# Choice rows fetched to 128 partitions, retention queries decayed on VectorE and the end of attention reordered, in a one-core decoder layer

## The chip, the cores and the metric

The kernel runs on one core of one Trainium2 chip. The metric is the device time of one execution in microseconds; the time of a kernel is the median over its runs. Engines are called PE (TensorE), DVE (VectorE), ACT (ScalarE), POOL (GpSimd) and SP (SyncE), as in the profile.

## The reference, cut to what matters

One decoder layer for 512 prompt tokens and 32 sample tokens (8 sequences of 4), model width 1024, all in float32:

```python
rq, rk, rv, rg, mq, mk, mv, ga, gb = split(x @ w_in)          # 7 groups of 512 columns, 2 gates of 1024
o_r = retention(rq, rk, rv)                                   # 4 heads of 128, chunks of 128, decays gamma_h**i
#     inside a chunk: q_dec = q * gamma_h**(i + 1) meets the state
o_r = silu(rg) * groupnorm(o_r) * gn_g                        # mean and variance over each head's 128 columns
o_m = moba_attention(mq, mk, mv)                              # 8 heads of 64, blocks of 256
merged = sigmoid(ga) * (o_r @ w_br_ret) + sigmoid(gb) * (o_m @ w_br_moba)
x1 = layer_norm(ALPHA * x + merged @ w_out)
# every token chooses 2 of 32 experts (best group of 4, then its best 2 experts)
y = layer_norm(ALPHA * x1 + sum over both choices of weight * expert(x1))
```

The outputs are y for prompt and samples, the new keys and values, and the retention states.

## The kernel before

Every large product is three products: an operand is split into a high part (rounded to a shorter float32 format) and a low part (the rest), and high*high, low*high and high*low are added in PSUM. A weight tile of 128 x 1024 comes into one of four ring buffers (`w_ring`); DVE makes its high part with a cast (L1432) and its low part with a subtraction (L1434) while PE works on the tile before.

The program is written by hand for each engine, with semaphores between them; each engine's queue runs strictly in its written order. The stages are:

1. **Projections.** 28 weight tiles, four for each of the seven groups, each giving 128 output columns for all 544 tokens (PE, L707 to L709, into two PSUM banks of 272 tokens each; even and odd tiles use different banks). The groups' order is the list `MK, RK, RV, RG, MV, MQ, RQ`. ACT evacuates the last two groups (L1139) into `fm`, where features lie on partitions. After the projections POOL multiplies the four heads of RQ by their decay in place (L1363, four instructions of 128 x 512, constant `qdec`), and PE waits for that (`s_qd`) before the retention scores.
2. **Attention.** A hand-written list `ORDER` (L436 on) gives the order in which all engines walk through scores (S), inversions of softmax sums (R), transposes of the probabilities (T), products (O), and a few single steps: `N` (group norm of the retention output: `std` is the square root on ACT, `rows` the scaling on DVE), `W` (splitting a gate weight tile) and `G` (a gate tile's matmuls). `turned(p)` transposes the probabilities of head pair p: PE transposes, ACT copies (L1172). `inv(p)` is DVE's multiplication by the inverse sums (L1505), which the transposes wait for. POOL's `mask_samples(g)` (L1351, L1354) spreads the samples' keys and values for a group of heads; DVE folds the result into the state (L1494).
3. **End of attention.** After the list PE transposes the five tiles of normed retention rows (128 tokens each, the last one 32 samples) into a PSUM bank, ACT copies their high part (L1212), DVE makes the low part (L1611); tile t + 1 waits for the low part of tile t - 1. Before that DVE norms the rows: 16 instructions (L1570) and four multiplications by the gate (L1572).
4. **Gates and branches.** 24 weight tiles (`TILES`): gate tiles a and b (ACT applies the sigmoid, L1204) and branch tiles r. Gate tile 0 is inside `ORDER`, the others follow the transposes of the retention rows. The split of tile m + 1 runs beside the matmuls of tile m; two buffers, `m % 2`.
5. **w_out, layer norm, router, routing.** ACT also casts a triangular constant (`earlier`, L1216), which routing needs.
6. **Experts.** 16 pairs of experts; their weights stream into 11 buffers, and results go by indirect DMA to `token_rows` in DRAM, 2 x 544 rows of 1024 floats: row c * 544 + t is choice c of token t.
7. **Tail.** SP waits until all expert rows are stored, then issues ten DMAs that bring the choice rows back (L675 to L684): for each tile t of 128 tokens and each choice c one DMA of 128 rows (512 KB) into `picked`. `picked` keeps a choice on 64 partitions: choice 0 on partitions 0 to 63, choice 1 on 64 to 127, and each partition holds two rows side by side (g = 0, 1: token g * 64 + p). PE then adds both choices with a folding matrix (L1098, the samples L1095), DVE and ACT norm (L1887 and after), POOL or DVE scales, SP stores.

The picks read, in the code:

```python
for c in range(2):
    rows = rows_d[c * T + t * P:c * T + t * P + r]
    if t < 4:
        sp.dma_start(picked[c * CAP:(c + 1) * CAP, t], rows.rearrange("(g p) n -> p g n", g=2)
                     ).then_inc(s_yg[t], 16)
```

with T = 544, P = 128, CAP = 64. PE waits for 32 on `s_yg[t]`.

Of the kernel before, what the change touches and what calls it, by code (L numbers as in the profile page):

```python
# [63 lines left out]
MK, RK, RV, RG, MV, MQ, RQ = range(7)  # L64
# [4 lines left out]
       ("cmask", RH * P), ("qdec", RH * P), ("room", 6 * P), ("kdec", RH * 4), ("sdecay", RH * NS), ("qdec_s", RH * NS), ("kdec_s", RH),  # L69
# [11 lines left out]
def constants():  # L81
# [17 lines left out]
    put("qdec", P, np.tile(np.stack([np.exp(g * (p + 1)) for g in lg], 0)[None], (P, 1, 1)))  # L99
# [49 lines left out]
def hybrid_step(nc, xT_d, x_d, w_tiles, w_out_d, w_router, b_router, b_merge, gn_g, ln1_g, ln1_b, ln2_g, ln2_b,  # L149
# [3 lines left out]
    with ExitStack() as ctx:  # L153
# [49 lines left out]
        oh_lo, oh_hi = under(0, [("slot_in_pair", [P, 2 * TT, P]), ("pair_of_slot", [P, 2 * TT, EVEN])])  # L203
        sel_t, = under(4096, [("selected", [P, TT, NE])])
# [22 lines left out]
        xg = [work[:, 0:1024], work[:, 1024:2048], w_ring[:, 3, :], work[:, 7168:8192]]  # L227
        cst = sb("cst", [P, NCONST])
# [4 lines left out]
        w_hi, w_lo = [w_hi0, w_hi1], [w_lo0, w_lo1]  # L233
# [44 lines left out]
        past_f = sb("past_f", [P, COLS])  # L278
        row_i = sb("row_i", [P, COLS], I32)
        row_o = sb("row_o", [P, 1], I32)  # L280
        earlier = sb("earlier", [P, 2 * P], F32R)
# [40 lines left out]
        s_qd = sem("retention_queries_decayed")  # L322
# [8 lines left out]
        s_rg = sem("rg_gated")  # L331
        dve_c = sem("dve_chain")
# [103 lines left out]
        def skv(g):  # L436
# [9 lines left out]
                 + [("N", ("rows",))] + turned(3) + O("sel", 1) + [("G", (0,))] + O("pv", 3))  # L446
# [38 lines left out]
        for _n in range(KD):  # L485
            TILES += [("r", _n)] + ([("a", _n + 2), ("b", _n + 2)] if _n + 2 < KD else [])
        TILE_AT = {"a": [28 + n for n in range(KD)], "b": [36 + 2 * n for n in range(KD)],
                   "r": [37 + 2 * n for n in range(KD)]}
        M_OF = {tile: m for m, tile in enumerate(TILES)}
# [13 lines left out]
        def _(sp):  # L503
# [194 lines left out]
        def _(pe):  # L698
# [58 lines left out]
            def scores(jb):  # L757
# [13 lines left out]
                elif jb[0] == "ret":  # L771
                    h = jb[1]
                    pe.wait_ge(s_qd, 1)
# [103 lines left out]
            def gate(m):  # L877
                kind, n = TILES[m]
                pe.wait_ge(s_spl, m + 1)
                if m < 2:  # L880
                    pe.wait_ge(s_su, nS)
                else:
                    pe.wait_ge(s_cgs, 2 * n - 1 if kind == "a" else 2 * n)
                b = 0 if kind == "a" else 2
                project_split(m % 2, b, 0, xa_hi, xa_lo)
                project_split(m % 2, b + 1, 1, xa_hi, xa_lo).then_inc(s_tile, 1)
# [10 lines left out]


            for t in range(TT):
                pe.wait_ge(s_gn, t + 1)  # L900
                if t < 2:
                    pe.wait_ge(s_tu, nT)
                else:
                    pe.wait_ge(s_olo, t - 1 if t < 4 else 4)
                b = t_bank(nT + t)
                if t < 4:
                    for c in range(4):
                        m = tr(ps[:, b, c * P:(c + 1) * P], rg_t[:, t, c * P:(c + 1) * P], P)
                else:
                    m = tr(ps[:, b, 0:P], xs, P)  # L910
                m.then_inc(s_ot, 1)

            def branches(m):
# [6 lines left out]
                for br_, (hi, lo) in enumerate(((R_HI, R_LO), (M_HI, M_LO))):  # L920
                    for half in range(2):
                        cols = slice(half * HALF, (half + 1) * HALF)
                        for k in range(4):
                            w = slice((4 * br_ + k) * P, (4 * br_ + k + 1) * P)
                            out = ps[:, 4 + 2 * br_ + half, 0:HALF]
                            mm(out, w_hi[m % 2][:, w], o_r[:, hi + k, cols], start=k == 0, stop=False)  # L926
                            mm(out, w_hi[m % 2][:, w], o_r[:, lo + k, cols], start=False, stop=False)  # L927
                            x = mm(out, w_lo[m % 2][:, w], o_r[:, hi + k, cols], start=False, stop=k == 3)  # L928
                x.then_inc(s_tile, 1)

            for m in range(1, 3 * KD):
# [172 lines left out]
        def _(act):  # L1104
# [31 lines left out]
            for g in (MQ, RQ):  # L1136
                for j in range(4):
                    act.wait_ge(s_proj, 4 * g + j + 1)
                    A(fm[:, 4 * FM_OF[g] + j, :].rearrange("p (h c) -> p h c", h=2),  # L1139
                      ps[:, 2 * (j % 2):2 * (j % 2) + 2, 0:HALF], ACT.Identity,  # L1140
                      scale=DH ** -0.5 if g == MQ else 1.0).then_inc(s_pev, 1)
# [36 lines left out]

            biases(0)
            for kind, jb in ORDER:  # L1180
# [13 lines left out]
                elif (kind, jb) == ("N", ("std",)):  # L1194
                    act.wait_ge(s_gst, 1)
                    A(gstd[:], gmv[:, :, 1], ACT.Sqrt, bias=C("eps")).then_inc(s_gsq, 1)

# [9 lines left out]
            for t in range(TT):  # L1207
                act.wait_ge(s_ot, t + 1)
                b = t_bank(nT + t)
                cols = slice(t * P, (t + 1) * P) if t < 4 else slice(NP, T)  # L1210
                r = P if t < 4 else NS
                A(o_r[:, R_HI:R_HI + 4, cols], ps[:, b, 0:4 * r].rearrange("p (c n) -> p c n", c=4), ACT.Identity  # L1212
                  ).then_inc(s_otc, 1)
                if t == 0:
                    gate_values(0)
            A(earlier[:], cst[:, CO["before"][0]:CO["before"][0] + 2 * P], ACT.Identity).then_inc(s_tri, 1)  # L1216
# [29 lines left out]
            for t in range(TT):  # L1246
# [9 lines left out]
                m.then_inc(s_x1c, 1)  # L1256
            act.wait_ge(s_gexp_i, 1)
# [49 lines left out]
        def _(pool):  # L1307
# [53 lines left out]
            for h in range(RH):  # L1361
                q = fm[:, 4 * FM_OF[RQ] + h, 0:NP].rearrange("p (c n) -> p c n", c=4)
                m = pv.tensor_tensor(q, q, C("qdec").rearrange("p (h n) -> p h n", h=RH)[:, h:h + 1, :]  # L1363
                                     .to_broadcast([P, 4, P]), ALU.mult)
            m.then_inc(s_qd, 1)
# [54 lines left out]
        def _(dve):  # L1420
# [37 lines left out]
            dve.wait_ge(s_cst, 16)  # L1458
# [103 lines left out]
            def norm_rows():  # L1562
                dve.wait_ge(s_gsq, 1)
                ch.link(v.reciprocal(gstd[:], gstd[:]))
                dve.wait_ge(s_mv, 16 * 12)
                for t in range(4):
                    for h in range(RH):
                        o = rk_t[:, t, h * P:(h + 1) * P]
                        n = 4 * h + t
                        m = v.tensor_scalar(o, o, gmv[:, n, 0:1], gstd[:, n:n + 1], ALU.subtract, ALU.mult)  # L1570
                    ch.link(m)
# [5 lines left out]
            def split_tile(m):  # L1577
                if m == 0:
                    dve.wait_ge(s_o, max(done("reto", 3), done("cross", 1)))
                    dve.wait_ge(s_s, used(("samp", 1)))  # L1580
                elif m == 1:
# [3 lines left out]
                split_weights(m % 2, m % 4, 16 * (8 + m // 4), 28 + m, s_spl)  # L1585

            for kind, jb in ORDER:
# [8 lines left out]
                elif kind == "W":  # L1596
                    split_tile(jb[0])


            split_tile(1)  # L1600
            for t in range(TT):
# [368 lines left out]
```

## Time and profile before

| | us |
|---|---|
| median of 3 runs | 690.81 |
| lowest, highest | 689.77, 691.32 |
| the profiled execution's own time | 689.35 |
| its span, first to last instruction | 687.5 |

| engine | busy us | share of the span |
|---|---|---|
| PE | 610.0 | 89% |
| DVE | 309.6 | 45% |
| ACT | 143.4 | 21% |
| POOL | 75.4 | 11% |

The mean granted clock of PE is 0.949 of full speed. The core moves 124.43 MB by DMA, 181 GB/s over the span. The profiled execution takes 1.85 us more than its span, and the median is 1.46 us above that execution. A row of a timeline has the start, the duration, the engine, the program's line, the operation, what it writes and reads, the shape, how many alike were put together, and in brackets the idle time before with what ended it. `SPq` is the DMA issue on SP's queue.

### The profile page before, as it was taken

The page shows a single profiled execution, that of the slowest core. Times are in us where ns is not written, and L with a number is a line of the kernel's source. Part 1 is how long each engine was busy: PE and PEld are TensorE (multiplying, and loading weights), DVE is VectorE, ACT ScalarE, POOL GpSimd, SP SyncE. Part 2 cuts the span into 40 slices and gives each one's busy share as a digit, 9 for nine tenths or more (in the row PEclk, how much of TensorE's full clock was granted, in tenths as well). Part 3 has the DMA queues.
Part 4 walks back from the last instruction along what each step waited for, and adds up shares of the span by engine and source line. Part 5 has one row for each costly group of instructions (what it writes and reads, how often), then busy time and mean ns, then how long its engine had stood idle before and what let it go on. Part 6 is the DMA issues. An engine that isn't in the chain of part 4 may idle for free.

```text
span 687.5 us, 10970 instructions
## 1 busy us (share of the span) xinstructions
PE 610.0 (89%) x4390; PEld 502.6 (73%) x4390; DVE 309.6 (45%) x602; ACT 143.4 (21%) x290; POOL 75.4 (11%) x78
## 2 busy tenths in 40 slices
PE   3999999999998798799999999999933999999863
PEld 2999999999975564699999998788732555554410
DVE  6344343444337568734445544464575122222126
ACT  0111011030155255310001112120111232322202
POOL 0101400021052000000000000000003122221114
PEclk9999999999998999989999999999955999999977
DMA  9425322136307435022333312595078799999195
GB/s 355 160 75 173 117 62 92 61 92 210 115 21 219 119 118 185 32 62 92 123 138 128 106 59 92 208 415 209 33 279 315 276 409 417 414 415 384 69 211 178
DMA packets 45977, 124.43 MB, mean 181 GB/s; under 512 B 6289, under 2 KB 19729, under 8 KB 41714
## 3 DMA queue, kind: packets, MB, share of 16 engines
q1 hardware_dynamic: 39888, 112.23, 46.1%
q0 software_dynamic: 4752, 8.93, 3.5%
q10 hardware_dynamic: 1298, 2.73, 1.0%
q8 instruction: 27, 0.44, 0.3%
q14 instruction: 12, 0.10, 0.0%
HBM read 114.62 MB, written 17.43 MB: 192 GB/s over the span
## 4 chain that ended last, share of the span: by engine, by line
PE 75%; DVE 8%; DMA 8%; issue 3%; ACT 3%; SPq 2%; POOLq 0%; DVEq 0%; ACTq 0%
PE ps L709 13%; PE ps L707 13%; PE ps L708 13%; PE ps L1035 6%; PE ps L702 6%; DMA scratch<-experts 3%; PE ps L1050 3%; DMA arena<-token_rows 3%; PE ps L926 2%; PE ps L983 2%; PE ps L928 2%; PE ps L927 2%; PE ps L985 2%; PE ps L984 2%; PE ps L769 1%
## 5 line engine op out<-in xcount | busy, mean ns | idle before, releaser
L707 PE MATMUL ps<-xa_hi,w_hi 128*128 128x272 f32 x704 | 205.8, 292 | 11.4 <-DVE xa_lo L1441 11.4
L709 PE MATMUL ps<-xa_hi,w_lo 128*128 128x272 f32 x704 | 204.4, 290 | 0.0
L708 PE MATMUL ps<-xa_lo,w_hi 128*128 128x272 f32 x704 | 203.8, 290 | 0.0
L707 PEld LDWEIGHTS ps<-xa_hi,w_hi 128*128 128x128 f32 x704 | 133.7, 190 | 12.7 <-issue 10.0
L708 PEld LDWEIGHTS ps<-xa_lo,w_hi 128*128 128x128 f32 x704 | 133.9, 190 | 0.0
L709 PEld LDWEIGHTS ps<-xa_hi,w_lo 128*128 128x128 f32 x704 | 133.6, 190 | 0.0
L1432 DVE CAST w_hi<-w_ring 128x1024 fp32r<-128x1024 f32 x52 | 37.9, 729 | 114.3 <-PE ps L709 85.0
L1434 DVE TENSOR_TENSOR w_lo<-w_ring,w_hi 128x1024 fp32r<-128x1024 f32 x52 | 65.7, 1263 | 1.8
L1035 PE MATMUL ps<-arena,work 128*64 128x256 f32 x384 | 49.7, 394 | 2.9 <-ACT work L1269 2.2
L1374 POOL DMA_INDIRECT work<-x_rows,idx_i x13 | 13.3, 1027 | 343.3 <-DVE idx_i L1814 312.9
L1035 PEld LDWEIGHTS ps<-arena,work 128*64 128x64 f32 x384 | 29.8, 141 | 17.6 <-ACT work L1269 2.9
L1452 DVE COPY arena<-ps 128x512 f32 x20 | 13.8, 690 | 59.8 <-PE ps L702 59.8
L1125 ACT ACTIVATE scratch<-ps 128x544 f32<-128x544 f32 x20 | 12.5, 624 | 125.2 <-PE ps L709 125.2
L926 PE MATMUL ps<-o_parts,w_hi 128*128 128x272 f32 x128 | 36.9, 288 | 1.6 <-DVE scratch L1623 1.6
L928 PE MATMUL ps<-o_parts,w_lo 128*128 128x272 f32 x128 | 36.9, 288 | 0.0
L927 PE MATMUL ps<-o_parts,w_hi 128*128 128x272 f32 x128 | 36.9, 288 | 0.0
L702 PE MATMUL ps<-cst,scratch 128*128 128x128 f32 (+1 forms) x180 | 30.1, 297 | 7.6 <-DVE scratch L1505 3.8
L1848 DVE COPY work<-ps 128x512 f32<-128x512 f32 x31 | 20.0, 686 | 36.5 <-PE ps L1050 36.5
L1204 ACT ACTIVATE scratch<-ps,bm 128x544 f32<-128x544 f32 x16 | 11.5, 716 | 112.7 <-PE ps L709 112.7
L702 PEld LDWEIGHTS ps<-cst,scratch 128*128 128x128 f32 (+1 forms) x180 | 20.7, 144 | 16.1 <-ACT arena L1172 7.7
L702 PEld LDWEIGHTS ps<-cst,work 128*128 128x128 f32 x120 | 14.0, 146 | 24.4 <-issue 24.4
L1842 DVE TENSOR_TENSOR work<-work,ps 128x128 f32<-128x128 f32 x16 | 4.6, 287 | 60.5 <-ACT work L1274 60.5
(263 smaller groups left out, 874.6 us busy)
## 6 DMA issues: line engine op xcount, KB each, us to landing
w_ring<-w_tiles SPq DMA_DIRECT2D x52, 512.0 KB, 3.5
arena<-experts SPq DMA_DIRECT2D x24, 1024.0 KB, 13.9
arena<-experts SPq DMA_DIRECT2D x24, 512.0 KB, 16.9
arena<-kT_pool SPq DMA_DIRECT2D x16, 256.0 KB, 3.1
out<-arena SPq DMA_DIRECT2D x4, 1024.0 KB, 5.4
arena<-v_pool SPq DMA_DIRECT2D x16, 256.0 KB, 2.9
arena<-token_rows SPq DMA_DIRECT2D x8, 512.0 KB, 11.3
cst<-experts SPq DMA_DIRECT2D x3, 1024.0 KB, 23.0
```

What stands on the lines that cost most here:

```text
L702: return nc.tensor.transpose(out, in_, ident[0:rows, 0:rows])
L707: mm(out, w_hi[b][:, w], x_hi[:, k_x, cols], start=start, stop=False)
L708: mm(out, w_hi[b][:, w], x_lo[:, k_x, cols], start=False, stop=False)
L709: return mm(out, w_lo[b][:, w], x_hi[:, k_x, cols], start=False, stop=stop)
L926: mm(out, w_hi[m % 2][:, w], o_r[:, hi + k, cols], start=k == 0, stop=False)
L927: mm(out, w_hi[m % 2][:, w], o_r[:, lo + k, cols], start=False, stop=False)
L928: x = mm(out, w_lo[m % 2][:, w], o_r[:, hi + k, cols], start=False, stop=k == 3)
L1035: m = mm(ps[s * CAP:(s + 1) * CAP, 2 + u, 0:2 * P], xgT[:, u, k, s * CAP:(s + 1) * CAP], wgu(slots[s], k), start=k == 0, stop=k == KD - 1)
L1050: m = mm(ps[s * CAP:(s + 1) * CAP, 4 + 2 * u + half, :], hidT[:, u, s * CAP:(s + 1) * CAP], wd(slots[s], half), start=True, stop=True)
L1432: v.tensor_copy(w_hi[b][:], w_ring[:, j, :]).then_inc(s_hi, 1)
L1434: v.tensor_tensor(w_lo[b][:], w_ring[:, j, :], w_hi[b][:].bitcast(F32), ALU.subtract).then_inc(done, 1)
L1848: m = v.tensor_copy(yo[:, u, q * 512:(q + 1) * 512], ps[:, 4 + 2 * u + q, :])
```

## The change

It has three parts.

**Retention queries.** The groups RQ and MQ change places in the order of projection. The four RQ tiles are no longer evacuated by ACT: DVE multiplies them by the decay while it reads them from PSUM (272 and 240 columns; 32 sample columns are copied), in the loop that also splits the weights. The constant `qdec` grows from 512 to 1088 columns. POOL's four multiplications and PE's wait for them go.

**End of attention.** The high parts of gate tiles 0 and 1 are cast on ACT; DVE only subtracts. Tile 1 gets a third buffer. The 16 scalings of the norm become ACT instructions with a scale and a bias (DVE prepares the bias with one small instruction); DVE keeps the multiplications by the gate. The transposes of the retention rows stand in `ORDER` between gate tile 0 and the last products, on five different PSUM banks, so that none waits for another's low part; gate tile 1 is the list's last entry and waits for all five low parts. The cast of `earlier` moves behind the last copy before routing.

**Tail.** One DMA fetches both choices of 64 tokens, for each tile two (g = 0, 1), and one for the samples.

```diff
-MK, RK, RV, RG, MV, MQ, RQ = range(7)
+MK, RK, RV, RG, MV, RQ, MQ = range(7)
...
-       ("cmask", RH * P), ("qdec", RH * P), ("room", 6 * P), ...
+       ("cmask", RH * P), ("qdec", RH * HALF), ("room", 6 * P), ...
...
-                 + [("N", ("rows",))] + turned(3) + O("sel", 1) + [("G", (0,))] + O("pv", 3))
+                 + turned(3) + [("N", ("rows",)), ("W", (1,))] + O("sel", 1) + [("G", (0,))]
+                 + [("X", (t,)) for t in range(TT)] + O("pv", 3) + [("G", (1,))])
...
+        def x_bank(t):
+            return (4, 5, 2, 3, 6 + (O_IDX[("pv", 3)] + 1) % 2)[t]
...
-                for c in range(2):
-                    rows = rows_d[c * T + t * P:c * T + t * P + r]
-                    if t < 4:
-                        sp.dma_start(picked[c * CAP:(c + 1) * CAP, t], rows.rearrange("(g p) n -> p g n", g=2)
-                                     ).then_inc(s_yg[t], 16)
-                    else:
-                        sp.dma_start(x_tm[(c + 1) * NS:(c + 2) * NS, t, :], rows).then_inc(s_yg[t], 16)
+                both = rows_d[0:2 * T].rearrange("(c x) n -> c x n", c=2)[:, t * P:t * P + r]
+                if t < 4:
+                    for g in range(2):
+                        sp.dma_start(picked[:, t, g], both[:, g * CAP:(g + 1) * CAP]).then_inc(s_yg[t], 16)
+                else:
+                    sp.dma_start(x_tm[NS:3 * NS, t, :], both).then_inc(s_yg[t], 16)
...
-                    pe.wait_ge(s_qd, 1)
...
-                pe.wait_ge(s_yg[t], 32)
+                pe.wait_ge(s_yg[t], 32 if t < 4 else 16)
...
+            def high_parts(m):
+                act.wait_ge(s_o, max(done("reto", 3), done("cross", 1)))
+                act.wait_ge(s_s, used(("samp", 1)))
+                act.wait_ge(s_w[m % 4], 16 * (8 + m // 4))
+                A(w_hi[w_buf(m)][:], w_ring[:, m % 4, :], ACT.Identity).then_inc(s_hi, 1)
+            def scaled_rows():
+                act.wait_ge(s_gnm, 1)
+                for t in range(4):
+                    for h in range(RH):
+                        o = rk_t[:, t, h * P:(h + 1) * P]
+                        n = 4 * h + t
+                        m = A(o, o, ACT.Identity, scale=gstd[:, n:n + 1], bias=gmv[:, n, 0:1])
+                    m.then_inc(s_nr, 1)
...
-            for h in range(RH):
-                q = fm[:, 4 * FM_OF[RQ] + h, 0:NP].rearrange("p (c n) -> p c n", c=4)
-                m = pv.tensor_tensor(q, q, C("qdec")..., ALU.mult)
-            m.then_inc(s_qd, 1)
...
+                if n < 24:
...
+                    h, b = n - 20, 2 * (n % 2)
+                    q, decay = fm[:, 4 * FM_OF[RQ] + h, :], C("qdec")[:, h * HALF:(h + 1) * HALF]
+                    skip = HALF % P
+                    v.tensor_tensor(q[:, 0:HALF], ps[:, b, 0:HALF], decay, ALU.mult)
+                    v.tensor_tensor(q[:, HALF:NP], ps[:, b + 1, 0:NP - HALF], decay[:, skip:skip + NP - HALF], ALU.mult)
+                    v.tensor_copy(q[:, NP:T], ps[:, b + 1, NP - HALF:HALF]).then_inc(s_pev, 1)
...
                 for t in range(4):
-                    for h in range(RH):
...
-                        m = v.tensor_scalar(o, o, gmv[:, n, 0:1], gstd[:, n:n + 1], ALU.subtract, ALU.mult)
-                    ch.link(m)
+                    dve.wait_ge(s_nr, t + 1)
                     v.tensor_tensor(rg_t[:, t, :], rg_t[:, t, :], rk_t[:, t, :], ALU.mult).then_inc(s_gn, 1)
```

On SP's queue, at the tail, the picks of before are these rows: ten DMAs, each writing 64 partitions of two rows of 1024 (the samples 32 partitions), released when all expert rows are stored.

```order
L675 REGISTER_ALU [waits expert_rows_stored1,expert_rows_stored0]
L681 DMA arena<-token_rows 64x2x1024 [waits overflow_row_done]
L681 DMA arena<-token_rows 64x2x1024 x7
L684 DMA arena<-token_rows 32x1024 x2
L687 DMA out<-arena 128x1024 [waits final_ready] x4
L689 DMA out<-arena 32x1024 [waits final_sample_ready]
```

The same place in the changed program:

```order
L686 REGISTER_ALU [waits expert_rows_stored1,expert_rows_stored0]
L692 DMA arena<-token_rows 128x1x1024 [waits overflow_row_done]
L692 DMA arena<-token_rows 128x1x1024 x7
L694 DMA arena<-token_rows 64x1x1024
L697 DMA out<-arena 128x1024 [waits final_ready] x4
L699 DMA out<-arena 32x1024 [waits final_sample_ready]
```

The eight picks of prompt rows stay eight, of the same 512 KB, at the same place and behind the same waits; each now writes one row of 1024 on 128 partitions, and its source is a pattern of 2 choices x 64 rows x 1024, the choices 544 rows apart. The two for the samples became one.

On ACT's queue, at the end of attention, before: L1172 is a copy of transposed probabilities, L1189 the high part of the last products, L1212 that of the retention rows, L1204 the sigmoid of a gate.

```order
L1172 ACTIVATE arena<-ps 128x128 [waits products_ready,probs_transposed]
L1193 ACTIVATE o_parts<-arena 128x4x32 [waits sample_queries_spread,products_used]
L1189 ACTIVATE o_parts<-ps 128x512 [waits products_ready]
L1212 ACTIVATE o_parts<-ps 128x4x128 [waits branch_transposed]
L1204 ACT_TABLE_LOAD
L1204 ACTIVATE scratch<-ps,bm 128x544 [waits gate_and_branch_tiles_done]
L1212 ACTIVATE o_parts<-ps 128x4x128 [waits branch_transposed] x3
L1212 ACTIVATE o_parts<-ps 128x4x32 [waits branch_transposed]
L1216 ACTIVATE earlier<-cst 128x256
```

The same place in the changed program, where L1185, L1224, L1211 and L1245 are those four, L1204 the norm's scalings and L1196 the cast of a weight tile's high part:

```order
L1185 ACTIVATE arena<-ps 128x128 [waits products_ready,probs_transposed]
L1204 ACTIVATE arena<-arena,gmv,gstd 128x128 [waits group_means_scaled]
L1204 ACTIVATE arena<-arena,gmv,gstd 128x128 x15
L1196 ACTIVATE w_hi<-w_ring 128x1024 [waits w_tile_loaded1,scores_ready,products_ready]
L1228 ACTIVATE o_parts<-arena 128x4x32 [waits sample_queries_spread,products_used]
L1211 ACTIVATE o_parts<-ps 128x4x128 [waits branch_transposed] x4
L1211 ACTIVATE o_parts<-ps 128x4x32 [waits branch_transposed]
L1224 ACTIVATE o_parts<-ps 128x512 [waits products_ready]
L1245 ACT_TABLE_LOAD
```

Sixteen scalings and a cast now stand ahead of the copies of the retention rows, those copies stand ahead of the last products' high part, and the sigmoid of gate tile 0 follows all of them.

## Rows read from the trace of the kernel before

**Rows 1.** The page: its first line, and the chain that ended last by engine.
```profile
span 687.5 us, 10970 instructions
...
PE 75%; DVE 8%; DMA 8%; issue 3%; ACT 3%; SPq 2%; POOLq 0%; DVEq 0%; ACTq 0%
```

**Rows 2.** Timeline of the tail (start us, duration us, engine, line, operation, tiles, shape, count).
```profile
652.64 5.21 SPq L681 DMA_DIRECT2D arena<-token_rows  x8
...
660.40 3.68 PE L1098 MATMUL ps<-arena,work 128*64 128x512 f32 x8 [4.61 <-DMA arena<-token_rows]
...
677.03 2.92 PE L1095 MATMUL ps<-arena,lg_s 96*32 96x512 f32 x4
...
677.14 1.30 DVE L1887 BATCH_NORM_STATS2 lst<-ps 128x6 f32<-128x512 f32 x2 [2.27 <-PE ps L1098]
...
680.11 1.26 DVE L1887 BATCH_NORM_STATS2 lst<-ps 32x6 f32<-32x512 f32 x2
```

**Rows 3.** Windows: experts streaming, and the tail's picks (busy us, PEclk, DMA share, GB/s).
```profile
560.00:570.00 10.00, 10.00 (x81) 5.78 (x81) 2.61 (x5) 3.19 (x6) 3.03 (x3) 1.00 1.02 417
...
655.70:660.40 4.70, 0.09 (x2) 0.00 (x1) 0.00 (x0) 0.00 (x0) 0.00 (x0) 0.81 1.03 223
```

**Rows 4.** Timelines of POOL, DVE and PE at the start of attention.
```profile
202.21 4.96 POOL L1363 TENSOR_TENSOR arena<-arena,cst 128x512 f32<-128x512 f32 x4
207.12 2.04 POOL L1351 TENSOR_TENSOR w_ring<-scratch,cst 128x128 f32<-128x128 f32 x4
209.13 1.08 POOL L1354 TENSOR_TENSOR w_ring<-arena,cst 128x512 f32<-128x512 f32 x1
...
204.82 3.62 DVE L1505 TENSOR_SCALAR scratch<-scratch,small 128x128 f32<-128x128 f32 x4
...
223.36 1.27 DVE L1505 TENSOR_SCALAR scratch<-scratch,small 128x128 f32<-128x128 f32 x4
...
204.27 1.14 PE L796 MATMUL ps<-w_ring,arena 32*128 32x512 f32 x8
208.49 2.81 PE L702 MATMUL ps<-cst,scratch 128*128 128x128 f32 x10 [3.08 <-DVE scratch L1505]
...
214.20 3.32 PE L769 MATMUL ps<-arena 64*128 64x128 f32 x16
```

**Rows 5.** Windows at the start and the end of attention, same columns as rows 3.
```profile
208.00:212.00 4.00, 3.31 (x13) 2.37 (x14) 3.96 (x9) 1.68 (x4) 2.21 (x4) 0.51 0.84 255
292.00:296.00 4.00, 2.69 (x12) 2.73 (x13) 2.05 (x4) 1.18 (x3) 0.00 (x0) 0.50 0.46 144
```

**Rows 6.** Groups by line and shape (count, busy us, mean ns, idle before).
```profile
L1432 DVE CAST w_hi<-w_ring 128x1024 fp32r<-128x1024 f32 x28 | 21.3, 760 | 43.7 <-PE ps L709 37.8 <-DMA w_ring<-w_tiles 6.0
L1452 DVE COPY arena<-ps 128x512 f32 x20 | 13.8, 690 | 59.8 <-PE ps L702 59.8
...
L1220 ACT ACTIVATE w_out_early<-arena 128x1024 fp32r<-128x1024 f32 x5 | 5.2, 1049 | 0.0
```

**Rows 7.** Timeline of the end of attention.
```profile
268.70 1.28 ACT L1196 ACT_TABLE_LOAD   x1
...
269.70 1.23 DVE L1434 TENSOR_TENSOR w_lo<-w_ring,w_hi 128x1024 fp32r<-128x1024 f32 x1
...
282.45 0.31 ACT L1193 ACTIVATE o_parts<-arena 128x128 fp32r<-128x128 f32 x1 [5.38 <-DVE arena L1549]
...
283.62 2.37 PE L830 MATMUL ps<-arena 128*64 128x512 f32 x16
...
285.93 1.09 PE L702 MATMUL ps<-cst,arena 128*128 128x128 f32 x8
...
290.04 1.94 PE L702 MATMUL ps<-cst,arena 128*128 128x128 f32 x8 [3.02 <-DVE o_parts L1611]
...
293.31 0.45 PE L702 MATMUL ps<-cst,arena 128*128 128x128 f32 x1 [1.32 <-DVE o_parts L1611]
...
301.24 0.72 ACT L1204 ACTIVATE scratch<-ps,bm 128x544 f32<-128x544 f32 x1 [6.87 <-PE ps L709]
```

More of the change, by code:

```diff
@@ L98, in constants @@
     put("cmask", P, np.stack([np.where(p[None, :] >= p[:, None], ks * np.exp(-g * (p[:, None] + 1)), 0) for g in lg], 1))
-    put("qdec", P, np.tile(np.stack([np.exp(g * (p + 1)) for g in lg], 0)[None], (P, 1, 1)))
+    put("qdec", P, np.tile(np.stack([np.exp(g * (np.arange(HALF) % P + 1)) for g in lg], 0)[None], (P, 1, 1)))
     put("kdec", P, np.tile(np.stack([ks * np.exp(g * (P - 1 - p)) for g in lg], 1)[:, :, None], (1, 1, 4)))
@@ L203, in hybrid_step @@
         oh_lo, oh_hi = under(0, [("slot_in_pair", [P, 2 * TT, P]), ("pair_of_slot", [P, 2 * TT, EVEN])])
+        earlier, = under(6912, [("earlier", [P, 2 * P])])
         sel_t, = under(4096, [("selected", [P, TT, NE])])
@@ L884, in gate, with turn_rows @@
                 b = 0 if kind == "a" else 2
-                project_split(m % 2, b, 0, xa_hi, xa_lo)
-                project_split(m % 2, b + 1, 1, xa_hi, xa_lo).then_inc(s_tile, 1)
+                project_split(w_buf(m), b, 0, xa_hi, xa_lo)
+                project_split(w_buf(m), b + 1, 1, xa_hi, xa_lo).then_inc(s_tile, 1)
+            def turn_rows(t):
+                pe.wait_ge(s_gn, t + 1)
+                if t < 2:
+                    pe.wait_ge(s_tu, nT)
+                elif t < 4:
+                    pe.wait_ge(s_su, nS)
+                else:
+                    pe.wait_ge(s_ou, done("sel", 1))
+                b = x_bank(t)
+                if t < 4:
+                    for c in range(4):
+                        m = tr(ps[:, b, c * P:(c + 1) * P], rg_t[:, t, c * P:(c + 1) * P], P)
+                else:
+                    m = tr(ps[:, b, 0:P], xs, P)
+                m.then_inc(s_ot, 1)
             for kind, jb in ORDER:
@@ L896, in _ @@
                     gate(jb[0])
[L899 to L911, printed above, removed]
+                elif kind == "X":
+                    turn_rows(jb[0])
             def branches(m):
@@ L1135, in _ @@
             A(rg_t[0:NS, 4, :], rg_t[0:NS, 4, :], ACT.Silu).then_inc(s_sig, 1)
[L1136 to L1141, printed above, removed]
+            act.wait_ge(s_pev, 2 + 4 * MQ)
+            for j in range(4):
+                act.wait_ge(s_proj, 4 * MQ + j + 1)
+                A(fm[:, 4 * FM_OF[MQ] + j, :].rearrange("p (h c) -> p h c", h=2),
+                  ps[:, 2 * (j % 2):2 * (j % 2) + 2, 0:HALF], ACT.Identity, scale=DH ** -0.5).then_inc(s_pev, 1)
             act.wait_ge(s_par, 64)
@@ L1196, in _ @@
                     A(gstd[:], gmv[:, :, 1], ACT.Sqrt, bias=C("eps")).then_inc(s_gsq, 1)
+                elif kind == "W":
+                    high_parts(jb[0])
+                elif kind == "X":
+                    turned_rows(jb[0])
+                elif (kind, jb) == ("N", ("rows",)):
+                    scaled_rows()
             def gate_values(m):
@@ L1205, in gate_values @@
                   bias=bm[:, 8 * u + n:8 * u + n + 1]).then_inc(s_cgs, 1)
[L1207 to L1216, printed above, removed]
+            gate_values(0)
             def wo_high(k):
@@ L1256, in _ @@
                 m.then_inc(s_x1c, 1)
+            A(earlier[:], cst[:, CO["before"][0]:CO["before"][0] + 2 * P], ACT.Identity).then_inc(s_tri, 1)
             act.wait_ge(s_gexp_i, 1)
@@ L1930 @@
     at = dict(zip((RQ, RK, RV, RG, MQ, MK, MV), range(0, 7 * G, G)))
-    order = [w[:, at[g]:at[g] + G] for g in (MK, RK, RV, RG, MV, MQ, RQ)] + [w[:, 7 * G:7 * G + D]]
+    order = [w[:, at[g]:at[g] + G] for g in (MK, RK, RV, RG, MV, RQ, MQ)] + [w[:, 7 * G:7 * G + D]]
     first = tiles(np.concatenate(order, 1))
```

86 lines of the change are left out of this document (50 added, 36 removed).

## The prediction, made before the changed kernel had run

> **What bounds the kernel now.** I read the page first: a span of 687.5 us, and 75% of the chain that ended last on PE [rows 1]. So time is won where PE waits, or where it runs at half its clock because it has just waited. Three such places are touched by the change, and I read the timeline of each: the tail, where PE waits for the choice rows; the start of attention, where it waits for DVE; the end of attention, where it waits for the low parts of the retention rows.
>
> In the tail the eight picks are issued in 5.21 us, and PE starts the first tile at 660.40 after an idle time that a DMA ended [rows 2]. The reader should see the window from 655.70: the 16 DMA engines are wholly busy (share 1.03) and still move only 223 GB/s, where the stream of experts, with the same share, moved 417 [rows 3]. Consecutive picks go to opposite halves of the partitions, and still no two of them make up 417 together. Hence I take the pace to be set inside each single transfer, by its own shape. Ten transfers carry 8 x 0.524 + 0.262 = 4.456 MB, which takes 20.0 us at 223 GB/s. After them comes a fixed end: PE starts the samples at 677.03 [rows 2], and the span ends 10.4 us later [rows 1].
>
> **The change, part by part.**
>
> *Retention queries.* POOL's four decays take 4.96 us, from 202.21 [rows 4]. Beside them DVE's four scalings took 3.62 us; the same four without them took 1.27. PE waited 3.08 us for these scalings and started the transposes at 208.49 [rows 4], and the clock there was 0.51, the lower of the two levels [rows 5]. Without the decays POOL is idle when the scalings start at 204.82. But the next work on POOL's queue, the samples' masks (2.04 + 1.08 us), waits only for PE's products of 204.27 + 1.14 = 205.41 [rows 4], and moves up against the last scalings. The gain lies between 1.2 us (two of four scalings are quick: half of 2.35) and 3.5 us (all 2.35, and the transposes of 208.49 to 214.20 gain about 1.2 at a higher clock). I take 2.3, since the collision moves and doesn't grow. The cost is on DVE in the projections. Per RQ tile it is a multiplication of 512 columns from PSUM in two pieces and a copy: 0.69 us for 512 columns [rows 6], with the extra starts about 1.0, four times. It has room: over 28 tiles it was idle for 43.7 us before its casts, 1.56 us a tile, most of that waiting for PE [rows 6]. So nothing for this; were the cover too short, 4 x 1.0 us less part of the 1.56, under 2 us. The larger constant is early work on a queue that then has slack: nothing.
>
> *End of attention.* PE's waits of 3.02 and 1.32 us for DVE's low parts [rows 7] go, since no transpose waits for another's low part; with them goes some of the stretch at clock 0.50 [rows 5]. What is late next: ACT. It now casts tile 0's high part between the square root and the copies of the last probabilities. Its table load ends at 268.70 + 1.28 = 269.98 [rows 7], the root takes about 0.3, the cast 1.05 [rows 6], DVE's subtraction 1.23, so the split ends at about 272.6, and not at 269.70 + 1.23 = 270.93 [rows 7]; the scalings for the last transposes stand behind it on DVE, so PE is 1.6 us late there. Then ACT does 16 scalings of up to 0.31 us [rows 7] and a cast of 1.05 [rows 6], 6.0 us in all, while PE works on gate tile 0; DVE, relieved of its own scalings, keeps up. PE's order then is: transposes of five tiles, at 1.09 us for two some 2.5 us, and the last products, 2.37 [rows 7]. Where before the transposes began at 285.93, PE will now have done both by 285.93 + 1.6 + 2.5 = 290.0, and gate tile 1 starts there, 3.4 us before 293.4 [rows 7]. DVE's five low parts fit behind ACT's copies before that. From 293.4 to 296 PE ran at half clock [rows 5], and half of that, 1.3 us, is won, and a little more until the clock rose: 5.0 us in all. Bounds: 2.5 us if ACT's chain is late by as much again, and 7 us if the delay of 1.6 is hidden and the whole first tile runs at the upper clock. The cast of `earlier` is moved to where ACT waits: nothing. Both gains reach the end, since each later transfer is released by progress on PE or DVE: **7.3 us** together (3.7 to 10.5).
>
> *Tail.* No row shows a transfer whose source has only two items in its outermost index (2 choices x 64 rows); before, it was 64 on both sides, and everything that ran at full rate had 128. The bounds are far apart. If all 16 engines carry it at the rate of the experts, it is 417 GB/s. If a transfer is dealt out to engines in equal parts of its outermost index, and both sides have to agree on the parts, only two are possible (2 parts of 64 rows): two engines of 417 / 16 = 26.1 GB/s, 52 GB/s in all, and the other fourteen idle. I take the second. What DMA does in one transfer follows its shape here, as the half rate of before shows, with every engine busy and neighbours on the queue no help; and the destination's 128 rows can't be dealt out 16 ways without cutting the source's two pieces of 64, and no transfer of this trace needed that. The Trainium skill ("DMA: Bandwidth & Descriptors", section "Why a DMA increments its semaphore by 16 and not by 1") states the rule outright: the engines are the largest number up to 16 that divides the slowest index of both patterns, which would be 2 here. No run so far shows a transfer that tells it.
>
> The sum: 4.456 MB at 52 GB/s are 85.7 us, from 655.7 to 741.4. The fixed end of 10.4 brings 751.8, the earlier gain takes off 7.3: a span of 744.5, that is 57.0 us more than 687.5. The profiled execution took 689.35 us and its kernel's median is 690.81, 1.46 above it; so 746.4 for a like execution, and **747.8 us** for the median.
>
> **The rivals.**
>
> *All 16 engines at full rate (the other side).* The half rate came from filling 64 partitions at a time; 128 now take 417 GB/s, and DVE becomes the bound of the tail. The first tile lands at 655.7 + 2.5 = 658.2, PE needs 3.68 us, DVE starts at 661.9 and needs 680.11 - 677.14 = 2.97 us a tile [rows 2]: the samples start on DVE at 673.8 instead of 680.11, 6.3 us gained. With the 7.3 it is **677.2 us**. For it: the partitions are what differs in rows 3 between the two rates. Against it: the source's outermost two. The turning point is where the picks take 20.0 + 7.3 us: 163 GB/s, between six and seven engines; with more than that at work the kernel is faster than before. The Trainium skill ("SBUF — State Buffer", section "Door 1: The DMA port swizzle (why [64,N] ≈ [32,N])") says that 64 partitions reach half of the ports, which is the case for this change. The trace agrees with that half, 223 against 417 GB/s.
>
> *The picks stay at 223 GB/s.* If reading scattered rows of 4 KB sets the pace, not the partitions, only the first two parts count: **683.5 us**.
>
> *The attention parts give nothing back.* The masks collide with DVE for as long as the decays did, and ACT's six microseconds hold up the transposes as much as the low parts did. With the slow tail that is 690.81 + 64.3 = **755.1 us**.
>
> *One engine alone.* 4.456 MB at 26.1 GB/s are 171 us: some 833 us.
>
> **How the numbers follow.** I give the forecast 0.78, the case without the attention gain 0.07, full rate 0.10, unchanged rate 0.03, one engine or something between 0.02. The forecast's own range: its gain of 3.7 to 10.5 gives -3.2 and +3.6; for the rate of an engine I allow 8% either way, as no row shows two engines alone: -6.3 and +7.4. That is 738 to 759; I widen it to 736 to 762, which takes in the case of 755. About 0.15 is left out, nearly all of it on the fast side. About 0.2% is what a measurement of this kernel can tell from no change, 1.4 us. Faster: full rate and unchanged rate, 0.13. Within 0.2%: some six engines, 0.01. Slower: the rest, 0.86.
>
> **What would show it.** Right: the tail's DMA share is near 2/16 = 0.12 at some 52 GB/s; PE's four L1098 groups start about 20 us apart, each after a wait for token_rows; the first picks land near 668, the last near 734. At the start of attention the first scalings take 1.3 to 2.5 us and the transposes start near 206.5; at the end no wait for a low part stands before gate tile 1, which starts near 287.7 at a clock near 1.0. Wrong: a tail at 400 GB/s, or L1887 without idle time in front. Then the number of engines, not the sum, is what failed. A wait of PE for ACT's copies before the transposes would put the miss into the second part.

## The result, and the profile after

The changed kernel takes 748.78 us (median of 4 runs, 747.80 to 751.37), the kernel before 690.37 us beside it. The ratio is 1.0851, 95% interval 1.0820 to 1.0881: slower by 58.4 us. The prediction said 747.8.

The page of the changed kernel, its span and the GB/s of its 40 slices:

```profile
span 745.9 us, 10971 instructions
...
GB/s 359 132 84 197 74 67 84 84 117 212 1 210 137 136 127 47 95 113 113 141 113 58 85 248 417 103 58 415 195 405 417 415 416 386 68 53 53 52 113 83
```

The span is 58.4 us longer than before [rows 1]. Behind the experts (405 to 417 GB/s) come slices at 52 and 53. The timeline of the tail, SP and then PE and one row of DVE, to be held against [rows 2]:

```profile
649.17 58.60 SPq L692 DMA_DIRECT2D arena<-token_rows  x8
707.81 4.08 SPq L694 DMA_DIRECT2D arena<-token_rows  x1
711.94 30.66 SPq L697 DMA_DIRECT2D out<-arena  x4
...
671.94 3.68 PE L1112 MATMUL ps<-arena,work 128*64 128x512 f32 x8 [19.62 <-DMA arena<-token_rows]
691.89 3.68 PE L1112 MATMUL ps<-arena,work 128*64 128x512 f32 x8 [16.27 <-DMA arena<-token_rows]
...
736.89 1.88 PE L1109 MATMUL ps<-arena,lg_s 96*32 96x512 f32 x4 [1.40 <-DMA arena<-token_rows]
...
695.62 1.29 DVE L1923 BATCH_NORM_STATS2 lst<-ps 128x6 f32<-128x512 f32 x2 [16.83 <-PE ps L1112]
```

PE starts a tile every 19.95 us, and each start waits for token_rows. Before, the second tile followed the first (660.40, [rows 2]) after 4.7 us:

```profile
665.12 3.68 PE L1098 MATMUL ps<-arena,work 128*64 128x512 f32 x8 [1.04 <-DMA arena<-token_rows]
```

DVE waits for PE. The windows of the same stretch, columns as in [rows 3]:

```profile
652.00:660.00 8.00, 0.32 (x1) 0.00 (x0) 0.00 (x0) 0.00 (x0) 0.00 (x0) 0.81 0.12 51
672.00:691.00 19.00, 3.62 (x8) 0.71 (x8) 2.98 (x6) 1.44 (x2) 2.33 (x1) 0.50 0.13 53
```

The DMA share is 0.12 to 0.13, as much as 2 busy engines of 16 (0.125), and 51 to 53 GB/s are moved. Before, the share was 1.03 at 223 GB/s [rows 3].

The two other places: PE at the start of attention, then the waits of PE from 266 us to 300 us, then PE and ACT at the end of attention.

```profile
205.52 1.14 PE L805 MATMUL ps<-w_ring,arena 32*128 32x512 f32 x8
...
207.40 0.98 PE L712 MATMUL ps<-cst,scratch 128*128 128x128 f32 x7 [0.74 <-DVE scratch L1542]
...
212.21 3.42 PE L779 MATMUL ps<-arena 64*128 64x128 f32 x16
```

```profile
PE ps L712 <- DVE scratch L1542: 2.3, 1, 2.3
PE ps L876 <- issue: 0.7, 1, 0.7
PE ps L712 <- ACT arena L1185: 0.6, 2, 0.4
```

```profile
264.58 2.37 PE L839 MATMUL ps<-arena 128*64 128x512 f32 x16
...
273.39 0.95 PE L712 MATMUL ps<-cst,scratch 128*128 128x128 f32 x7 [2.30 <-DVE scratch L1542]
...
280.04 0.57 PE L717 MATMUL ps<-xa_hi,w_hi 128*128 128x272 f32 x1
...
288.34 2.02 PE L712 MATMUL ps<-cst,arena 128*128 128x128 f32 x17
290.29 2.37 PE L839 MATMUL ps<-arena 128*64 128x512 f32 x16
292.60 0.39 PE L717 MATMUL ps<-xa_hi,w_hi 128*128 128x272 f32 x1
...
298.93 0.72 ACT L1245 ACTIVATE scratch<-ps,bm 128x544 f32<-128x544 f32 x1 [3.59 <-PE ps L719]
```

The waits for low parts (L1611 before, 3.02 and 1.32 us in [rows 7]) are gone. In their place stands one wait of 2.3 us for DVE's scaling of the last head pair (L1542), ahead of gate tile 0, and that tile runs from 280.04 to 288.34. The same three places before (the last products of the pair ahead, the last transposes, gate tile 0's first matmul), and then a window of gate tile 0 before and two of the changed kernel:

```profile
265.25 2.37 PE L830 MATMUL ps<-arena 128*64 128x512 f32 x16
...
272.47 0.96 PE L702 MATMUL ps<-cst,scratch 128*128 128x128 f32 x7 [0.71 <-DVE scratch L1505]
...
277.41 0.37 PE L707 MATMUL ps<-xa_hi,w_hi 128*128 128x272 f32 x1
```

```profile
280.00:284.00 4.00, 4.00 (x32) 3.67 (x32) 2.35 (x8) 0.31 (x1) 0.00 (x0) 1.00 0.00 0
```

```profile
276.00:280.00 4.00, 3.95 (x18) 3.31 (x19) 0.00 (x0) 2.69 (x7) 0.00 (x0) 0.50 0.03 6
280.00:284.00 4.00, 4.00 (x18) 4.00 (x19) 1.75 (x3) 4.00 (x12) 0.00 (x0) 0.50 0.00 0
```

The wait was 0.71 us before, and the granted clock in gate tile 0 was 1.00; in the changed kernel it is 0.50 up to 284, the lower of the two levels. ACT's second sigmoid comes at 298.93, before at 301.24 [rows 7]; the picks are issued at 649.17, before at 652.64 [rows 2]. So 3.5 us were won up to the tail in these two executions, and the tail lost the rest.

### The profile page after: what moved, and what is told of

Its sections match the earlier page's. It is cut to its first block and busy times, and to the rows that moved or that the text cites. A ratio compares the mean times of both kernels' runs of the same rounds, so it can differ in the third digit from the quotient of the medians.

```text
span 745.9 us, 10971 instructions
## 1 busy us (share of the span) xinstructions
PE 613.7 (82%) x4390; PEld 505.2 (68%) x4390; DVE 304.5 (41%) x597; ACT 148.9 (20%) x304; POOL 70.7 (9%) x74
## 5 line engine op out<-in xcount | busy, mean ns | idle before, releaser
L1112 PE MATMUL ps<-arena,work 128*64 128x512 f32 x32 | 14.6, 1064 | 68.6 <-DMA arena<-token_rows 68.6
L1462 DVE TENSOR_TENSOR w_lo<-w_ring,w_hi 128x1024 fp32r<-128x1024 f32 x50 | 63.2, 1264 | 1.7
L1112 PEld LDWEIGHTS ps<-arena,work 128*64 128x64 f32 x32 | 3.1, 218 | 79.2 <-DMA arena<-token_rows 74.3
L1049 PEld LDWEIGHTS ps<-arena,work 128*64 128x64 f32 x384 | 29.9, 142 | 17.7 <-ACT work L1302 2.9
L1923 DVE BATCH_NORM_STATS2 lst<-ps 128x6 f32<-128x512 f32 (+1 forms) x10 | 6.5, 687 | 81.5 <-PE ps L1112 81.3
L1245 ACT ACTIVATE scratch<-ps,bm 128x544 f32<-128x544 f32 x16 | 11.5, 716 | 109.4 <-PE ps L719 109.4
```

The source lines that it names most:

```text
L1049: m = mm(ps[s * CAP:(s + 1) * CAP, 2 + u, 0:2 * P], xgT[:, u, k, s * CAP:(s + 1) * CAP], wgu(slots[s], k), start=k == 0, stop=k == KD - 1)
L1462: v.tensor_tensor(w_lo[b][:], w_ring[:, j, :], w_hi[b][:].bitcast(F32), ALU.subtract).then_inc(done, 1)
```

## The experiments

The code cuts leave out the semaphore increments and, but for what is shown, the samples' transfers.

**Where the loss lies.** The picks alone, in both directions. First the changed kernel with the picks of before:

```diff
-both = rows_d[0:2 * T].rearrange("(c x) n -> c x n", c=2)[:, t * P:t * P + r]
-sp.dma_start(picked[:, t, g], both[:, g * CAP:(g + 1) * CAP])
+rows = rows_d[c * T + t * P:c * T + t * P + r]
+sp.dma_start(picked[c * CAP:(c + 1) * CAP, t], rows.rearrange("(g p) n -> p g n", g=2))
```

> The changed kernel with the ten pick transfers of before; all else as changed. In the profiles the picks begin 3.5 us earlier than before (649.2 and 652.6 us). Theory (the pick transfer alone carries the loss): the tail is as long as before's, so about 686.5 us, 3 to 5 us under before. Rival (the new end of attention makes later stages slower too): 689 to 692 us. If the tail stays slow with the old transfers, the theory falls.

Measured: 685.22 us against 690.68 (ratio 0.9926, 0.9906 to 0.9945), 5.5 us under before and so a little more than the 3 to 5 expected. Then the opposite edit, the kernel before with the new picks:

> The kernel before with nothing but the changed pick transfers. Theory (they alone carry the loss): 62 us more than before, about 752.5 us, 51 to 53 GB/s and a DMA share of 0.12 in the tail. Rival (the loss needs the rest of the change): under 700 us.

Measured: 754.40 us against 690.69, one execution of each, +63.7; its picks move 52 to 53 GB/s at a share of 0.13. The changed kernel is 63.6 us above its own version with the old picks. The two agree: the picks carry the whole loss, and the rest of the change is a gain of 5.5 us.

**How many engines.** The source's outermost index was then set to 4, 8 and 16, with the same 512 KB to the same 128 partitions:

```diff
-sp.dma_start(picked[:, t, g], both[:, g * CAP:(g + 1) * CAP])
+at = 32 * (2 * t + g)
+sp.dma_start(picked[:, t, g], rows_d[0:2 * T].rearrange("(i x) n -> i x n", i=4)[:, at:at + 32])
```

> The changed kernel; each pick of a tile reads 4 blocks of 32 rows, evenly spaced over the 1088 rows, instead of 2 blocks of 64, again to 128 partitions and again 512 KB; the samples come as before. So the rows that are added belong to other tokens; the amount of work is the same. Theory (as many engines as the source's outermost index has): 4 engines, 105 GB/s, prompt picks in 40 us, about 705.5 us. Rival (either all engines or two, whatever the index): 748 or 681 us.

> The same with 8 blocks of 16 rows (rows of other tokens, the same amount of work). Theory: 8 engines, 210 GB/s, prompt picks in 20 us, about 686 us. Rival: 748 or 681 us, as above.

> The same with 16 blocks of 8 rows (rows of other tokens, the same amount of work). Theory: 16 engines, some 415 GB/s, DVE paces the tail, about 680.5 us. Rival (blocks that are apart in memory are slow by themselves): no faster than 210 GB/s, 686 us or more.

Measured: 711.70, 690.87 and 682.42 us, one execution of each; what they show is read from their traces. A window of each during the picks, 4, 8 and 16 in turn:

```profile
660.00:670.00 10.00, 3.68 (x8) 0.77 (x8) 1.35 (x3) 0.00 (x0) 0.00 (x0) 0.50 0.26 105
```

```profile
650.00:655.00 5.00, 0.00 (x0) 0.00 (x0) 0.00 (x0) 0.00 (x0) 0.00 (x0) 0.94 0.51 137
```

```profile
656.00:658.00 2.00, 2.00 (x8) 0.31 (x4) 0.00 (x0) 0.00 (x0) 0.00 (x0) 0.50 1.03 238
```

The share goes 0.13, 0.26, 0.51, 1.03, as much as 2, 4, 8 and 16 busy engines: the source's outermost count, each time. That is the rule of the Trainium skill ("DMA: Bandwidth & Descriptors", section "Why a DMA increments its semaphore by 16 and not by 1"): the largest number up to 16 that divides the slowest index of both patterns. All four counts divide the destination's 128; a count that doesn't was not tried. The rate is another matter. Two and four engines move 26 GB/s each. Eight began at 17 each, 137 GB/s where 210 were expected, and reached 26 each later in the same picks:

```profile
664.00:667.00 3.00, 2.60 (x8) 0.69 (x8) 0.00 (x0) 1.15 (x1) 1.74 (x1) 0.60 0.51 205
```

Sixteen blocks gave 15 an engine and missed the 415 GB/s that were expected. So the theory holds for the engines; for the rate it holds with two and four, with eight only late, and with sixteen blocks it falls. The times of four and eight blocks were 6.2 and 4.9 us above the expected ones. With eight the slow beginning is a reason; with four the rate was as expected, and the miss was not followed up.

**Whole rows.** The picks with one piece of 128 neighbouring rows to 128 partitions, and the fold done with diagonals of 128 x 128:

```diff
-sp.dma_start(picked[:, t, g], both[:, g * CAP:(g + 1) * CAP])
+sp.dma_start(picked[:, t, c], rows)
...
-m = mm(ps[g * CAP:(g + 1) * CAP, 2 * t + half, :], dg[:, g, t], picked[:, t, g, cols], ...)
+m = mm(ps[:, 2 * t + half, :], dg[:, c, t], picked[:, t, c, cols], ...)
```

> The changed kernel with each choice's 128 rows fetched to 128 partitions by one transfer: partition = token, both choices side by side, the outermost index 128 on both sides; the fold is done with diagonals of the weights, 128 x 128, and the samples come in two transfers as before. Theory (the outermost index of the source sets the number of engines): all 16 engines at some 415 GB/s, DVE paces the tail at 3 us a tile, about 680.5 us. Rival (what slows the picks is 128 partitions, or rows of 4 KB): the tail stays at 52 to 223 GB/s, 686 us or more.

Measured: 683.40 us (ratio 0.9904, 0.9880 to 0.9928), 2.9 above the expected 680.5. A window of its picks, then its fold in the timeline of PE, and then the issue of its picks and of those of the kernel with the old ones:

```profile
654.00:656.00 2.00, 1.61 (x4) 0.87 (x5) 0.00 (x0) 0.00 (x0) 0.00 (x0) 1.00 1.03 418
```

```profile
654.39 13.97 PE L1112 MATMUL ps<-arena,work 128*128 128x512 f32 x32 [2.47 <-DMA arena<-token_rows]
```

```profile
649.49 4.69 SPq L692 DMA_DIRECT2D arena<-token_rows  x10
```

```profile
648.86 5.23 SPq L692 DMA_DIRECT2D arena<-token_rows  x8
```

The transfer runs at 418 GB/s, and PE no longer waits between tiles. But the fold now takes 13.97 / 4 = 3.5 us a tile, where two folds of 64 columns took 1.94 at full clock, so PE paces the tail, not DVE as expected. From the issue of the picks to the end it is 678.8 - 649.5 = 29.3 us, against 684.5 - 648.9 = 35.6 with the old picks. The medians put the gain at 1.8 us, and their intervals overlap; the profiled execution of this kernel was its fastest, at a mean granted clock of 0.959 where its three others had 0.953. The two kernels with the later split, further down, show the same: 31.0 against 36.2 us from issue to end in the traces, 1.9 us by the medians. How much of the 5 to 6 us of the traces is typical stays open.

**What holds a transfer with all 16 engines at half rate.** Three further kernels, one execution of each:

> The changed kernel with the picks of before, but a partition takes two neighbouring rows (2p and 2p + 1) instead of p and p + 64: the source is one piece of 128 rows, the destination is still 64 partitions of 8 KB (rows of other tokens inside a tile, the same amount of work). Theory (filling half of the partitions is what held the picks of before at 223 GB/s): 220 GB/s again, about 685 us. Rival (the source in two pieces held them): some 415 GB/s, 680 to 683 us.

> The run with sixteen blocks moved only some 236 GB/s with all 16 engines busy, while whole rows moved 416 to the same partitions. Here again 16 blocks of 8 rows, but only 9 rows apart, 36 KB instead of 272 KB (rows of other tokens, the same amount of work). Theory (reading 16 places far apart is what is slow): some 400 GB/s while the picks run. Rival (engines dealt one block of 8 rows each meet at the same partitions' entries, however far the blocks): some 236 GB/s again.

> Sixteen blocks of 8 rows, far or close, ran at 236 to 250 GB/s with all engines busy, 128 neighbouring rows at 416, to the same partitions. Here each pick reads 128 single rows, every second one, so the source is not one piece but has 128 in its outermost index (rows of other tokens, the same amount of work). Theory (the two-level source, blocks with rows inside, is what makes 16 engines slow): some 415 GB/s. Rival (any source that is not one piece is slow): some 240 GB/s.

Windows of the three, in this order:

```profile
658.00:660.00 2.00, 0.88 (x4) 0.24 (x4) 1.24 (x2) 0.00 (x0) 0.00 (x0) 0.50 1.02 221
```

```profile
656.00:658.00 2.00, 0.91 (x4) 0.07 (x3) 1.05 (x2) 0.00 (x0) 0.00 (x0) 0.50 1.03 248
```

```profile
654.00:656.00 2.00, 0.00 (x0) 0.00 (x0) 0.00 (x0) 0.00 (x0) 0.00 (x0) 1.00 1.02 233
...
660.00:662.00 2.00, 2.00 (x10) 0.48 (x8) 1.58 (x4) 0.08 (x1) 0.00 (x0) 1.00 1.02 418
```

One piece of source into 64 partitions stays at 221 GB/s (684.23 us), so the half rate of the picks of before belongs to their destination, 64 partitions of two rows, and not to their source in two pieces. The Trainium skill ("SBUF — State Buffer", section "Door 1: The DMA port swizzle (why [64,N] ≈ [32,N])") has 64 partitions reach half of the ports; 221 against 418 GB/s agrees with it. Blocks close together are as slow as blocks far apart (248 GB/s, 680.55 us), so the distance is not it. Single rows began at 233 GB/s and rose to 418 while the picks ran (681.42 us); that fits neither side of the expectation, and it is what the eight blocks did too (137, later 205). What slows sixteen engines on blocks of 8 rows was not settled.

**The end of attention.** The list with the split of gate tile 0 behind the last inversion, on the kernel with the picks of before:

```diff
-[("T", ("samp", 1)), ("N", ("std",)), ("W", (0,))] + inv(3) + O("sampv", 1)
+[("T", ("samp", 1)), ("N", ("std",))] + inv(3) + [("W", (0,))] + O("sampv", 1)
```

> As the run with the picks of before, and in the list the split of gate tile 0 stands behind the inversion of the last head pair instead of ahead of it, on ACT and DVE. Theory (PE's wait of 2.30 us before the last transposes, and the half clock that follows it into gate tile 0, come from that split): PE waits under 1 us there, gate tile 0 runs at full clock, 4 to 5 us less than the run with the picks of before, about 682 us. Rival (ACT's 16 scalings and DVE's multiplications are the bound behind gate tile 0): PE only waits later, before the transposes of the retention rows, and the gain is under 1.5 us.

Measured: 682.43 us (ratio 0.9878, 0.9849 to 0.9906), 2.8 us under the version without this edit by the medians, between the theory's 4 to 5 and the rival's 1.5. Three rows of PE without it (the last transposes, the samples' products and gate tile 0), then with it, and then the second sigmoid without and with it:

```profile
273.19 0.96 PE L713 MATMUL ps<-cst,scratch 128*128 128x128 f32 x7 [2.30 <-DVE scratch L1543]
...
278.27 1.73 PE L884 MATMUL ps<-cst,arena 128*128 128x16 f32 x8
279.83 0.57 PE L718 MATMUL ps<-xa_hi,w_hi 128*128 128x272 f32 x1
```

```profile
268.64 0.98 PE L713 MATMUL ps<-cst,scratch 128*128 128x128 f32 x7
...
272.78 0.97 PE L884 MATMUL ps<-cst,arena 128*128 128x16 f32 x8
273.61 0.37 PE L718 MATMUL ps<-xa_hi,w_hi 128*128 128x272 f32 x1
```

```profile
298.74 0.72 ACT L1246 ACTIVATE scratch<-ps,bm 128x544 f32<-128x544 f32 x1 [3.59 <-PE ps L720]
```

```profile
291.98 0.72 ACT L1246 ACTIVATE scratch<-ps,bm 128x544 f32<-128x544 f32 x1 [4.55 <-PE ps L720]
```

The wait of 2.30 us is gone, and so is the half clock behind it (the granted clock is 1.00 from 268 to 284; without the edit it is 0.50 from 276 to 284): the samples' eight products take 0.97 us and not 1.73. This is no accident of one execution. In all nine traces with the split ahead of the inversion PE waits 2.3 us here, and gate tile 0 takes 8.2 to 8.7 us; in the two with the later split it takes 6.1, in the three with the old end of attention 6.2. The second sigmoid comes at 291.98 in place of 298.74; 2.2 us of that the execution had brought along from earlier (its last products of the pair ahead begin at 262.20, without the edit at 264.38), so 4.6 are the edit's, as expected. PE then waits 0.52 and 0.94 us ahead of gate tile 1, which is what came of the rival. Some 1.5 us go again in w_out, where PE waits 2.05 us in either kernel; the window of five us behind that wait, without the edit and with it:

```profile
436.20:441.20 5.00, 5.00 (x23) 4.08 (x23) 1.43 (x2) 0.83 (x1) 0.00 (x0) 1.00 1.02 394
```

```profile
429.40:434.40 5.00, 5.00 (x17) 3.96 (x16) 1.47 (x2) 0.86 (x1) 0.00 (x0) 0.69 1.03 396
```

**Queries alone.** The first part of the change on the kernel before:

> The kernel before with the first part alone: groups swapped, RQ decayed by DVE out of PSUM, POOL's four multiplications and PE's wait gone (and the two small buffers moved that make room for the longer constant). Picks and end of attention as before. The changed kernel's trace has the last of the first transposes done 2.0 us earlier, although PE came to attention 1.2 us later. Theory (this part gives 2.3 to 3.2 us, the end of attention the other 2 to 3 of the 5.5 that the changed kernel with the picks of before gained): about 687.5 us. Rival (the end of attention gives nothing): about 685.2 us. Rival (this part is lost again before the tail): 690 us or more.

Measured: 687.42 us against 691.36 (ratio 0.9951, 0.9930 to 0.9972). That is 3.4 us by the ratio, near the theory's 2.3 to 3.2. The end of attention then has the rest of the 0.0074, 1.7 us. The two intervals (0.9930 to 0.9972 and 0.9906 to 0.9945) overlap, so the times alone hardly tell this from nothing. The traces agree with it: from the last products of the pair ahead to the second sigmoid it is 301.24 - 265.25 = 36.0 us before, 298.93 - 264.58 = 34.4 in the changed kernel, and 34.4 again with the old picks.

**Both edits.** Whole rows and the later split:

> Both edits together, whole rows of a choice and the split behind the inversion. If the two gains are independent, as they lie in different stages, about 676 us: 680.5 less 4 to 5. If the split's gain is lost again before the tail, as much as the run with whole rows alone.

Measured: 680.49 us (ratio 0.9850, 0.9822 to 0.9878), the fastest of the versions that pick the right rows, 1.5% under before. It is 2.9 us under whole rows alone, so the gain of the split is kept. The 676 was missed by 4.5: whole rows had missed their part by 2.9, and the split gave 2.8 to 2.9 us where 4 to 5 had been put in.

## Why the prediction was right, point by point

- **The tail.** Right in mechanism and size. Predicted: two engines, 52 GB/s, 0.12, tiles 20 us apart. Measured: 51 to 53 GB/s, 0.12 to 0.13, 19.95 us. From the issue of the picks to the samples' matmuls the prediction had 741.4 - 652.6 = 88.8 us, the trace 736.9 - 649.2 = 87.7. Predicted loss 57.0 + 7.3 = 64.3 us, measured 63.6 and 63.7. The fixed end was 9.0 us (745.9 - 736.9) and not 10.4. The rivals with all engines at full rate, or with the old rate, fell with the share of 0.12. The premise of the first, that 64 partitions halve the rate, was nevertheless right: 128 partitions reach 418 GB/s if the source lets them.
- **Start of attention.** Predicted 2.3 us (1.2 to 3.5), measured 3.4. The collision did move, as said: the scalings of the first head took 1.27 us again, and the second group (1.88 us) met the masks. The term was too small because I let two of the first four collide; what came is nearly the case of the upper bound. In the traces PE goes from the products at 204.27 to the next scores at 214.20 in 9.9 us before [rows 4], from 205.52 to 212.21 in 6.7 in the changed kernel, and in 6.1 with the queries alone.
- **End of attention.** Predicted 5.0 us (2.5 to 7), measured about 1.7, so by the traces (1.6) below the lower bound, though the interval of the times reaches past it. The step that failed is "PE will now have done both by 285.93 + 1.6 + 2.5 = 290.0": it adds the lateness to the old times and puts the clock at nothing. The lateness itself was right: the wait grew from 0.71 to 2.30 us, by 1.6. The clock did not fall in the wait: the seven transposes right behind it took 0.95 us, as before (0.96). It fell in the transposes after them and stayed low into gate tile 0, which took 288.34 - 280.04 = 8.3 us where it had taken 283.62 - 277.41 = 6.2. From the last products of the pair ahead (they begin at 264.58, before at 265.25) to the end of gate tile 0 the changed kernel loses 5.4 us: 283.62 - 265.25 = 18.4 became 288.34 - 264.58 = 23.8. Of these 1.6 are the wait, 1.7 lie between it and gate tile 0, and 2.1 in that tile. From there to the second sigmoid it wins 7.0: 301.24 - 283.62 = 17.6 became 10.6. The forecast had 6.6 for that gain and 1.6 for that loss. Gate tile 1, expected near 287.7, started at 292.60, at a granted clock of 1.00 as forecast.
- **DVE's work in the projections and the longer constant.** Nothing, as predicted: PE's only long wait there is the one at the very start, 10.1 us in both kernels, and from the first transfer of kT_pool to the first of v_pool it is 145.9 us in both (57.89 to 203.78 and 59.15 to 205.04). The 1.3 us by which the changed kernel is late are there at its beginning, and the kernel before with the new picks alone, which has the old constant, was as late (59.36).
- **The sum.** 747.8 against 748.78. Part of that closeness is luck. The span of the profiled execution was to be 744.5 and was 745.9: the gain up to the picks was 3.5 us in it and not 7.3, which makes it 3.8 longer, and the picks and the fixed end together were 2.4 shorter than forecast.

## What to carry to other kernels

In these runs the source's outermost count, 2, 4, 8 or 16, decided how many engines carried a transfer to 128 partitions. Before a destination is widened to more partitions, look at what the source's outermost index becomes, and cut the transfer so that both sides have 128 plain rows: here that gave 418 GB/s in place of 53. When an instruction is put in front of work that PE waits for, price the half clock that can follow the wait, not only the wait: here 1.6 us of lateness cost over 5.

## What was not expected of the hardware

SP was held for 58.6 us by the issue of eight transfers to two engines. Eight of the same size took 25.2 us to four engines, 8.8 to eight, 5.1 to sixteen, and 5.21 before [rows 2]. The issue of the stores of y stood behind them and began at 711.94, though POOL had finished the first tile at 682.45. Here it cost nothing that shows: the last tile's store was issued at 742.27, and POOL had finished that tile at 742.25.

A wait of PE of the same length was followed by the lower clock in one execution and not in another. These are the same eight matmuls after the same DVE result, before and after:

```profile
263.30 2.02 PE L769 MATMUL ps<-arena 64*128 64x384 f32 x8 [1.29 <-DVE small L1474]
```

```profile
261.12 3.54 PE L779 MATMUL ps<-arena 64*128 64x384 f32 x8 [1.30 <-DVE small L1511]
```

1.5 us hang on that; the granted clock was 1.00 from 260 to 264 before, and 0.50 from 262 to 264 after. All fourteen traces have this wait of 1.3 us; in seven the matmuls take 2.02 us, in seven 3.04 to 3.54. Of the twelve with the new queries five are quick, and both with the old ones; whether the new queries make the lower clock more likely, two traces cannot say. The first matmuls of the program differ in a similar way: the changed kernel's take 0.43 us each up to 17.2 us, those before only up to 13.2 and then 0.29. The profile's column of the granted clock shows 1.00 there in both, so no row shows that this is the clock. Each of the two is about the size of the spread between the runs of one kernel, 690.37 being the median of 689.77 to 691.32.

Eight engines did not keep the 26 GB/s of two and four from the start when their source was in blocks of 16 rows (17 GB/s each, later 26), and sixteen on blocks of 8 rows did not reach it (15 GB/s each), with all of them shown as busy.
